# A hybrid SSD, MLA and expert trunk: last weight pieces by token block, the norm's root on ScalarE, gate products and angles elsewhere

## The chip, the cores and the metric

The kernel runs on one core of a Trainium2 chip. The time is device microseconds of one execution; three runs gave 1702.69, 1702.69 and 1695.53 us, median 1702.69. Lines (L557) are lines of the kernel before. PE is TensorE, DVE VectorE, ACT ScalarE, POOL GpSimd and SP the queue that issues the weight loads.

## The reference

A trunk of two layers on 256 tokens of width 1024, in float32. Each layer has a token mixer and a channel mixer, each behind an RMS norm with shift and scale from a conditioning vector c, and each added to x through a gate that also comes from c:

```python
for i in range(DEPTH):
    mod = c @ ada_w[i] + ada_b[i]
    shift1, scale1, gate1, shift2, scale2, gate2 = jnp.split(mod[:, None, :], 6, axis=-1)
    h = rms_norm(x, norm1_g[i]) * (1.0 + scale1) + shift1
    y = ssd_mixer(h, ...) if i == 0 else mla_mixer(h, positions, ...)
    x = x + gate1 * y
    h = rms_norm(x, norm2_g[i]) * (1.0 + scale2) + shift2
    y = swiglu(h, ...) if i == 0 else moe_swiglu(h, router_w, ...)
    x = x + gate2 * y
```

The first layer has an SSD mixer and a dense SwiGLU of width 2816; the second has multi-head latent attention (MLA), whose rotary embedding takes sines and cosines of the positions, and a top-2-of-8 expert SwiGLU of width 3584.

## The kernel before, in words

The tokens are two blocks of 128 (NB = 2). Every weight matrix is loaded once, in chunks of 1 MB into three slots (`raw`); SP issues the loads in one fixed order (`stream`, L250 to L283) and waits ahead of each until the chunk three places before has been used up (L1812 to L1822). A chunk is two *pieces*. So that float32 accuracy is kept, ScalarE writes a rounded high part of each piece (`whi`, `act_split`, L406) and VectorE the rest (`wlo`, `dve_split`, L419); four slots hold split pieces, and three pieces are split ahead (AHEAD). `natural` (L544) makes three products per piece, block and output half: high by high, high by low, low by high. It waits for `lo_ready` and counts `weights_used` up at its end, by which the slot is freed.

Between the weight chunks lie 48 adaLN chunks. VectorE multiplies each by its part of c and adds it up in `acc` (`dve_ada`, L432), in the order of the stream and so in between the splits; its `ada_done` frees the slot. Where eight are added up, TensorE sums over the partitions (`mod`, L490): eight products of one column for each of shift and scale (L500), and for a gate two fills of four wide products with a bias product each (L511, L512), which VectorE copies to `gates` (L1269).

Where one mixer ends and the next begins, the work stands in this order. TensorE ends the output product into four PSUM banks (SSD output L691, SwiGLU output L721, MLA output L804). `residual` (L1298) splits up to three pieces of the next stage, waits for the last piece's `weights_used`, and for each block multiplies by the gate and adds to `xres`. ScalarE squares and sums each block (L949); GpSimd takes mean and power -1/2 (L1724 to L1734); VectorE scales the row (L1276). `norm_to_T` (L516) waits for both blocks and transposes in four fills of two PSUM banks; for each fill, that is a *pair* of 128-row slices, VectorE applies scale and shift to get `hT` (L1287), ScalarE makes the high part `hTh` (L962) and VectorE the low part `hTl` (L1295, `lo_made`). Then TensorE makes the two gate products of the third that is needed later (`mod(2, [1, 2])`, L695, and `mod(5, [1, 2])`, L724), waits for all four pairs and starts the next stage.

That sequence stands three times: behind the SSD output, behind the SwiGLU output, and behind the MLA output, where the router's products follow and no gate products. The SwiGLU is made in six tiles of up to 512 columns; for each, ScalarE takes Silu of the gate side (L1070) and makes the high part of the previous tile's transpose (`aTh`, L1060), and VectorE multiplies (L1473) and makes the low part (L1460). VectorE computes the rotary angles at the start of MLA (L1487 to L1495, eleven small operations), ScalarE their sines (L1090), VectorE the cosines (L1523). MLA's input product takes four pieces (L726), the latent norm and the up-projections follow, then GpSimd's rotation (L1792 to L1773) and attention. In the router, ScalarE's Exp (L1162) stands behind the copies of h (L1159) and ahead of VectorE's gates, the places of the tokens and the gather (L836).

## Time and profile before

| | |
|---|---|
| median of three runs | 1702.69 us |
| profiled execution, its own time | 1703.92 us |
| its span, first to last instruction | 1702.1 us |
| busy: PE, DVE, ACT, POOL | 93%, 82%, 62%, 5% |
| mean granted clock of TensorE | 0.955 |
| chain that ended last: PE, DVE, DMA, ACT | 78%, 9%, 6%, 3% |

The shares are means over stages: the experts, from some 693 us to the end, fill most of them. What a change at an earlier place is worth is read from the chain and the timelines there. A time in a row is in us from the span's start; `x2` counts instructions merged in the row. In the windows, PEclk is the clock that TensorE was granted, 1.00 being 2.4 GHz and 0.50 being 1.2 GHz. PE's transposes and products of float32 leave two records each.

### The profile page before, as it was taken

The numbers are of one execution on the slowest core, as the hardware profiler recorded it, in microseconds if no ns is written. First come the engines' busy times: TensorE is split into PE (matmuls) and PEld (weight loads), VectorE is DVE, ScalarE is ACT, GpSimd is POOL, SyncE is SP. The second block draws the span as 40 slices with busy tenths as digits, with TensorE's granted clock in tenths as the row PEclk, the third lists the DMA queues.
The fourth block names the chain that finished last, engine by engine and source line by source line (L and its number), as shares of the span: only waits on it lengthen the run. The fifth ranks groups of instructions, "written<-read, shape, count | busy, mean of one in ns | idle before, by whom it ended". The sixth has DMA issues, their size and how long they took to land.

```text
span 1702.1 us, 22168 instructions
## 1 busy us (share of the span) xinstructions
PE 1575.5 (93%) x7736; PEld 1325.2 (78%) x7736; DVE 1396.9 (82%) x1547; ACT 1056.5 (62%) x1274; POOL 80.4 (5%) x90
## 2 busy tenths in 40 slices
PE   3999888899997697899999999999999999999996
PEld 2897776778886576788888888888888888888885
DVE  5898677677676764798998998998998998998996
ACT  1564543343332431687887887887887887877873
POOL 0002350000000310000000000000000000000000
PEclk9899889899998797899999999999999999999998
DMA  8468219588793204599999999999999999999992
GB/s 319 125 201 308 85 60 335 184 289 288 246 350 96 99 1 149 191 364 349 358 366 349 357 359 359 352 366 354 348 370 341 364 368 344 358 358 348 367 365 107
DMA packets 146806, 480.69 MB, mean 282 GB/s; under 512 B 8874, under 2 KB 23488, under 8 KB 140608
## 3 DMA queue, kind: packets, MB, share of 16 engines
q1 hardware_dynamic: 142112, 478.69, 76.3%
q10 hardware_dynamic: 4640, 1.30, 0.3%
q8 instruction: 32, 0.52, 0.1%
q14 instruction: 22, 0.18, 0.0%
HBM read 478.92 MB, written 1.05 MB: 282 GB/s over the span
## 4 chain that ended last, share of the span: by engine, by line
PE 78%; DVE 9%; DMA 6%; ACT 3%; POOL 2%; issue 2%; ACTq 0%; DVEq 0%; POOLq 0%
PE bank L557 65%; PE bank L620 3%; PE bank L536 2%; DMA raw<-in_ffn_w_in_dram 2%; PE bank L836 2%; DVE acc L441 2%; DVE wlo L427 2%; ACT whi L415 1%; DMA raw<-in_ssd_w_in_dram 1%; DMA raw<-in_ssd_w_out_dram 1%; DMA raw<-in_ada_w_dram 1%; PE bank L500 1%; DVE hT L1287 1%; PE bank L670 1%; POOL zs L1760 1%
## 5 line engine op out<-in xcount | busy, mean ns | idle before, releaser
L464 DVE TENSOR_TENSOR wlo<-double,whi 128x1024 fp32r<-128x1024 f32 x448 | 530.8, 1221 | 37.8 <-ACT whi L455 25.5
L455 ACT ACTIVATE whi<-double 128x1024 fp32r<-128x1024 f32 x448 | 464.6, 1060 | 87.8 <-PE bank L557 69.9
L557 PE MATMUL bank<-whi,xeTh 128*128 128x512 f32 x896 | 293.8, 398 | 4.3 <-DVE wlo L464 4.3
L557 PE MATMUL bank<-wlo,xeTh 128*128 128x512 f32 x896 | 287.8, 391 | 0.0
L557 PE MATMUL bank<-whi,xeTl 128*128 128x512 f32 x896 | 287.6, 391 | 0.0
L464 DVE TENSOR_TENSOR wlo<-more_raw,whi 128x1024 fp32r<-128x1024 f32 x224 | 266.9, 1222 | 16.1 <-ACT whi L455 8.4
L415 ACT ACTIVATE whi<-raw 128x1024 fp32r<-128x1024 f32 (+1 forms) x142 | 145.6, 1050 | 206.6 <-DMA raw<-in_ffn_w_in_dram 56.0
L455 ACT ACTIVATE whi<-more_raw 128x1024 fp32r<-128x1024 f32 x224 | 235.6, 1062 | 53.1 <-PE bank L557 51.0
L427 DVE TENSOR_TENSOR wlo<-raw,whi 128x1024 fp32r<-128x1024 f32 (+1 forms) x142 | 170.6, 1226 | 84.5 <-ACT whi L415 84.0
L557 PEld LDWEIGHTS bank<-whi,xeTl 128*128 128x128 f32 x896 | 168.8, 188 | 36.2
L557 PEld LDWEIGHTS bank<-wlo,xeTh 128*128 128x128 f32 x896 | 168.8, 188 | 35.3
L557 PEld LDWEIGHTS bank<-whi,xeTh 128*128 128x128 f32 x896 | 165.3, 189 | 38.0 <-DVE wlo L464 7.2
L557 PE MATMUL bank<-whi,eTh 128*128 128x512 f32 x448 | 140.3, 394 | 0.0
L557 PE MATMUL bank<-wlo,eTh 128*128 128x512 f32 x448 | 138.1, 390 | 0.0
L557 PE MATMUL bank<-whi,eTl 128*128 128x512 f32 x448 | 138.0, 389 | 0.0
L557 PE MATMUL bank<-whi,hTh 128*128 128x512 f32 (+1 forms) x272 | 105.5, 388 | 6.2 <-DVE wlo L427 6.2
L441 DVE SCALAR_TENSOR_TENSOR acc<-raw,c_cols,acc 128x2048 f32<-128x2048 f32 x42 | 99.4, 2367 | 9.1 <-DMA raw<-in_ada_w_dram 8.5
L557 PE MATMUL bank<-wlo,hTh 128*128 128x512 f32 (+1 forms) x272 | 104.0, 382 | 0.0
L557 PE MATMUL bank<-whi,hTl 128*128 128x512 f32 (+1 forms) x272 | 103.9, 382 | 0.0
L557 PEld LDWEIGHTS bank<-wlo,eTh 128*128 128x128 f32 x448 | 84.1, 188 | 17.7
L557 PEld LDWEIGHTS bank<-whi,eTl 128*128 128x128 f32 x448 | 84.1, 188 | 17.7
L557 PEld LDWEIGHTS bank<-whi,eTh 128*128 128x128 f32 x448 | 82.3, 188 | 15.9 <-DVE wlo L464 0.3
(313 smaller groups left out, 2009.1 us busy)
## 6 DMA issues: line engine op xcount, KB each, us to landing
double<-in_moe_w_in_dram SPq DMA_DIRECT2D x80, 2048.0 KB, 8.1
more_raw<-in_moe_w_in_dram SPq DMA_DIRECT2D x32, 2048.0 KB, 7.7
double<-in_moe_w_out_dram SPq DMA_DIRECT2D x32, 2048.0 KB, 9.7
raw<-in_ada_w_dram SPq DMA_DIRECT2D x48, 1024.0 KB, 5.1
more_raw<-in_moe_w_out_dram SPq DMA_DIRECT2D x24, 2048.0 KB, 9.3
raw<-in_ffn_w_in_dram SPq DMA_DIRECT2D x22, 1024.0 KB, 6.0
raw<-in_ssd_w_in_dram SPq DMA_DIRECT2D x20, 1024.0 KB, 5.4
raw<-in_ffn_w_out_dram SPq DMA_DIRECT2D x11, 1024.0 KB, 5.7
```

What stands on the lines that cost most here:

```text
L415: act.activation(piece_tile(whi, p, stream[s][1]), half_of(raw, s % RAW_SLOTS, p % 2, stream[s][1]), ACT.Copy).then_inc(hi_ready, 1)
L427: dve.tensor_tensor(piece_tile(wlo, p, stream[s][1]), half_of(raw, s % RAW_SLOTS, p % 2, stream[s][1]), piece_tile(whi, p, stream[s][1]).b ...
L441: dve.scalar_tensor_tensor(acc[:, :], w_k, c_k, acc[:, :], ALU.mult, ALU.add).then_inc(ada_done, 1)
L455: act.activation(whi[:, p % SPLIT_SLOTS, :], moe_raw(j), ACT.Copy).then_inc(hi_ready, 1)
L464: dve.tensor_tensor(wlo[:, p % SPLIT_SLOTS, :], moe_raw(j), whi[:, p % SPLIT_SLOTS, :].bitcast(F32), ALU.subtract).then_inc(lo_ready, 1)
L500: last = pe.matmul(t[:, i:i + 1], acc[:, (h * KD + k) * P:(h * KD + k + 1) * P], ones[:, 0:1], start=True, stop=True)
L536: last = pe.transpose(t[:, i * P:(i + 1) * P], v, ident)
L557: last = pe.matmul(view, xx, ww[:, kk * width + c0:kk * width + c1], start=(k == 0 and i == 0), stop=(k == ktot - 1 and i == 2))
L620: last = pe.matmul(bank[ch % 2 * 2 + i][:, 0:SEQ], ww, xx[:, k, :], start=(k == 0 and j == 0), stop=(k == KD - 1 and j == 2))
L670: last = pe.matmul(bank[b][:, h * HDIM:(h + 1) * HDIM], decay[:, b, h, :], xdt[:, b, h * HDIM:(h + 1) * HDIM], start=True, stop=True)
L836: last = pe.matmul(t[:, j * P:(j + 1) * P], h2n[:, b, k * P:(k + 1) * P], place_m[:, b, :], start=(b == 0), stop=(b == NB - 1))
L1287: ins = dve.tensor_scalar(hT[:, k, :], src[:, j * SEQ:(j + 1) * SEQ], modc[:, l, sub, 0, k:k + 1], modc[:, l, sub, 1, k:k + 1], ALU.mult, ...
```

## The change

Five things are changed. (1) The last two pieces of the SSD, SwiGLU and MLA output products are taken together, block by block (`last_two`): both pieces for block 0, then both for block 1; the residual of block 0 waits for block 0 alone. Both pieces' low parts must be there first. VectorE and ScalarE split two pieces of the next stage ahead of the residual and the norm, where they split three. (2) In the three norms behind them the mean and root are ScalarE's Sqrt, and VectorE takes the reciprocal; the first norm stays as it was. A Sqrt of one column ahead of the last pieces brings its table in. (3) The gate products leave `norm_to_T`. Those of the first layer follow the SSD output's last piece, into banks 1 and 2; those of the second follow MLA's last up-projection, into banks 6 and 7; ScalarE copies both. (4) The first products of SwiGLU and MLA wait for hTl pair by pair. (5) The angles and sines are made in the SwiGLU's tile 1, the cosines in tile 2, and the router's weights are loaded behind the norm ahead of the SwiGLU, into a place of their own.

```diff
@@ -513,7 +517,19 @@
                         last.then_inc(*n.made(t_full))
-        def norm_to_T(src, between=None, split=True):
+        def gate_products(third, half, outs):
+            pe.wait_ge(ada_done, KD * (third + 1))
+            for i, t in enumerate(outs):
+                for j in range(4):
+                    k = 4 * i + j
+                    o, row = t[:, j * P:(j + 1) * P], third // 3 * 48 + third % 3 * 16 + half * KD + k
+                    pe.matmul(o, ones, acc[:, (half * KD + k) * P:(half * KD + k + 1) * P], start=True, stop=False)
+                    last = pe.matmul(o, ident[0:96, row:row + 1].to_broadcast([96, P]), ada_rows[:, :],
+                                     start=False, stop=True)
+                last.then_inc(gate_full, 1)
+        def norm_to_T(src):
             pe.wait_ge(*n.next(xn_ready, NB))
@@ -524,10 +540,23 @@
                 last.then_inc(*n.made(t_full))
-            if between:
-                between()
-            if split:
-                pe.wait_ge(*n.next(lo_made, KD // 2))
+        def last_two(p, lhs, k0, ktot, outs, ready=lambda: None):
+            pe.wait_ge(lo_ready, p + 2)
+            ready()
+            for b, views in enumerate(outs):
+                for i in range(2):
+                    h, l = whi[:, (p + i) % SPLIT_SLOTS, :], wlo[:, (p + i) % SPLIT_SLOTS, :]
+                    xh, xl = lhs(k0 + i, b)
+                    for j, (xx, ww) in enumerate(((xh, h), (xh, l), (xl, h))):
+                        for view, c0, c1 in views:
+                            last = pe.matmul(view, xx, ww[:, c0:c1], start=False,
+                                             stop=(k0 + i == ktot - 1 and j == 2))
+                    if b == NB - 1:
+                        last.then_inc(weights_used, 1)
+                if b == 0:
+                    last.then_inc(block0_full, 1)
         def transposes(views):
@@ -685,14 +714,16 @@
         n.skip(y_used)
-        for k in range(EARLY, DI // P):
+        for k in range(EARLY, DI // P - 2):
             if k % 4 == 0:
                 wait_fill(group_fill[k // 4])
             natural(first["ssd_out"] + k, pair(ygTh, ygTl), k, 1, DI // P, D, ssd_outs)
+        last_two(first["ssd_out"] + DI // P - 2, pair(ygTh, ygTl), DI // P - 2, DI // P, ssd_outs)
         mod(2, [0])
-        norm_to_T(xn2, lambda: mod(2, [1, 2]))
+        gate_products(2, 1, bank[1:3])
+        norm_to_T(xn2)
         p = first["ffn_in"]
@@ -705,6 +736,9 @@
                 for k0 in range(0, KD, kc):
+                    if m == 0 and side == 0:
+                        pe.wait_ge(*n.next(lo_made))
+                        pe.wait_ge(gate_ready, 2)
                     natural(p, pair(hTh, hTl), k0, kc, KD, width,
@@ -715,14 +749,16 @@
                                                         for i in range(ffn_tiles[-1][1] // P)])
-        for k in range(FFN // P):
+        for k in range(FFN // P - 2):
             if k % 4 == 0:
                 wait_fill(tile_fill[k // 4])
             natural(first["ffn_out"] + k, pair(aTh, aTl), k, 1, FFN // P, D, wide_outs)
-        norm_to_T(xn2, lambda: mod(5, [1, 2]))
+        last_two(first["ffn_out"] + FFN // P - 2, pair(aTh, aTl), FFN // P - 2, FFN // P, wide_outs)
+        norm_to_T(xn2)
         for q in range(4):
+            pe.wait_ge(*n.next(lo_made))
             natural(first["mla_in"] + q, pair(hTh, hTl), 2 * q, 2, KD, TILE,
@@ -750,6 +786,8 @@
         fills_at["acc_read"] = n.done[id(t_full)]
+        pe.wait_ge(*n.next(dve_read))
+        gate_products(5, 1, ybank)
         for i in range(MH // 2):
@@ -798,13 +837,13 @@
                     natural(first["mla_out"] + k, pair(oTh, oTl), k, 1, MH, D, wide_outs)
-        for k in range(EARLY, MH):
-            if k >= MH - 2:
-                pe.wait_ge(*n.next(lo_made))
+        for k in range(EARLY, MH - 2):
             natural(first["mla_out"] + k, pair(oTh, oTl), k, 1, MH, D, wide_outs)
-        norm_to_T(xn2, split=False)
+        last_two(first["mla_out"] + MH - 2, pair(oTh, oTl), MH - 2, MH, wide_outs,
+                 lambda: pe.wait_ge(*n.next(lo_made, 2)))
+        norm_to_T(xn2)
         wait_fill(n.done[id(t_full)])
@@ -942,12 +981,18 @@
             if first["conv"] < next_piece < first["moe"]:
-                act_split(act, at, next_piece + AHEAD - 1)
+                act_split(act, at, next_piece + 1)
             for b in range(NB):
                 if x_event is not None:
                     act.wait_ge(*n.next(x_event))
-                act.activation(scratch[:, b, :], xres[:, b, :], ACT.Square,
-                               accum_out=small[:, b:b + 1]).then_inc(*n.made(ssq_ready))
+                ins = act.activation(scratch[:, b, :], xres[:, b, :], ACT.Square, accum_out=small[:, b:b + 1])
+                if x_event is None:
+                    ins.then_inc(*n.made(ssq_ready))
+                else:
+                    ins.then_inc(*n.made(sumsq_ready))
+                    act.wait_ge(*n.last())
+                    act.activation(small[:, 2 + b:3 + b], small[:, b:b + 1], ACT.Sqrt, bias=eps[:, 0:1],
+                                   scale=1.0 / D).then_inc(*n.made(std_ready))
             if load:
@@ -970,6 +1015,14 @@
             n.skip(t_drained, k)
+        def sqrt_table():
+            act.activation(eps[:, 1:2], eps[:, 0:1], ACT.Sqrt)
+        def copy_gates(banks):
+            for i in range(2):
+                act.wait_ge(*n.next(gate_full))
+                act.activation(gates[:, 1, i * TILE:(i + 1) * TILE], banks[i][:, :], ACT.Copy).then_inc(gate_ready, 1)
         act.wait_ge(x_landed, 16)
@@ -1046,12 +1099,14 @@
                 skip_fills(1)
+        act.wait_ge(eps_ready, 1)
+        sqrt_table()
         act_split(act, at, first["ssd_out"] + DI // P - 1)
         skip_fills(1)
-        norm(first["ffn_in"], xn2, x_ready)
-        skip_fills(2)
+        norm(first["ffn_in"], xn2, x_ready, lambda: copy_gates(bank[1:3]))
+        act.dma_start(w_router[:, :, :], rows_of(router_w[0], 0, KD, 0, NEXP)).then_inc(router_landed, 16)
         q = first["ffn_in"] - 1
@@ -1069,6 +1124,9 @@
             ins.then_inc(*n.made(gate_read))
+            if m == 1:
+                act.wait_ge(*n.next(trig_in))
+                act.activation(trig[:, 0:2], trig[:, 2:4], ACT.Sin).then_inc(*n.made(trig_ready))
             if m:
@@ -1079,15 +1137,13 @@
         n.skip(t_drained, 2 * len(ffn_tiles) + sum(mod_fills(third) for third in (3, 4)))
+        sqrt_table()
         act_split(act, at, first["ffn_out"] + FFN // P - 1)
         norm(first["mla_in"], xn2, x_ready, lambda: act.dma_start(
             w_kpe[:, :, :], rows_of(mla_w_in[0], 0, KD, 2 * RANK, ROPE)).then_inc(kpe_landed, 16))
-        skip_fills(2)
-        act.wait_ge(*n.next(trig_in))
-        act.activation(trig[:, 0:2], trig[:, 2:4], ACT.Sin).then_inc(*n.made(trig_ready))
         q = first["mla_in"] + 3
@@ -1125,6 +1181,7 @@
                         *n.made(sq_ready))
+                    copy_gates(ybank)
                     act.wait_ge(*n.next(sqrt_in))
@@ -1146,12 +1203,12 @@
         skip_fills(MH)
+        sqrt_table()
         act_split(act, at, first["mla_out"] + MH - 1)
-        norm(first["moe"], xn2, x_ready, lambda: act.dma_start(
-            w_router[:, :, :], rows_of(router_w[0], 0, KD, 0, NEXP)).then_inc(router_landed, 16), split=False)
+        norm(first["moe"], xn2, x_ready, split=False)
         skip_fills(2)
@@ -1272,7 +1329,12 @@
             for b in range(NB):
-                dve.wait_ge(*n.next(rstd_ready))
+                if at_start:
+                    dve.wait_ge(*n.next(rstd_ready))
+                else:
+                    dve.wait_ge(*n.next(std_ready))
+                    dve.reciprocal(small[:, 4 + b:5 + b], small[:, 2 + b:3 + b]).then_inc(*n.made(dve_step))
+                    dve.wait_ge(*n.last())
                 dve.tensor_scalar(dst[:, b, :], xres[:, b, :], small[:, 4 + b:5 + b], None, ALU.mult).then_inc(
@@ -1295,12 +1357,17 @@
                                       ALU.subtract).then_inc(*n.made(lo_made))
-        def residual(q, sub, scratch, banks=bank):
+        def residual(q, sub, scratch, banks=bank, between=None):
             if q + 1 < first["moe"]:
-                dve_split(dve, at, q + AHEAD)
-            dve.wait_ge(weights_used, q + 1)
+                dve_split(dve, at, q + 2)
             for b in range(NB):
+                if b == 0:
+                    dve.wait_ge(*n.next(block0_full))
+                else:
+                    if between:
+                        between()
+                    dve.wait_ge(weights_used, q + 1)
                 for half in range(2):
@@ -1446,11 +1514,9 @@
         residual(first["ssd_out"] + DI // P - 1, 0, xn2, ssd_banks)
-        mod(2, [0])
-        norm(0, 1, xn2, first["ffn_in"])
-        mod(2, [1, 2])
+        norm(0, 1, xn2, first["ffn_in"], lambda: mod(2, [0]))
         q = first["ffn_in"] - 1
@@ -1459,9 +1525,31 @@
                               aTh[:, dst[0], dst[1]].bitcast(F32), ALU.subtract).then_inc(*n.made(t_drained))
+        tr = lambda i: trig[:, i].rearrange("p b f -> p (b f)")
+        def angles():
+            step(dve.tensor_copy(small[:, 6:8], pos_i[:, :]))
...
+        def cosines():
+            dve.wait_ge(*n.next(trig_ready))
...
         for m, (c0, width) in enumerate(ffn_tiles):
             q += KD * width // PIECE
             dve_split(dve, at, q + AHEAD)
+            if m == 1:
+                angles()
+            if m == 2:
+                cosines()
             if m:
@@ -1477,22 +1565,12 @@
         dve_split(dve, at, first["ffn_out"] + FFN // P - 1)
+        dve.wait_ge(gate_ready, 2)
         residual(first["ffn_out"] + FFN // P - 1, 1, xn2)
         norm(1, 0, xn2, first["mla_in"])
-        mod(5, [1, 2])
-        tr = lambda i: trig[:, i].rearrange("p b f -> p (b f)")
...
@@ -1799,12 +1874,9 @@
                        q_nat[:, b, :, NOPE + H2:QK], over(0), over(4), rope_ready if b else pool_step)
-        for phase in range(2 * DEPTH - 1):
-            norm_factors()
-            if phase == 1:
-                pool.wait_ge(*n.next(ssq_ready))
-                rstd(8, 4, 12, 16, RANK)
-                rope()
+        pool.wait_ge(*n.next(ssq_ready))
+        rstd(8, 4, 12, 16, RANK)
+        rope()
     @block.sync
```

## Rows read from the trace of the kernel before

**Rows 1.** The chain that ended last, 280 to 330 us: start, us, what.

```profile
295.04 1.21 DVE xn L1306 x2
299.99 1.16 ACT xn L949 x2
302.15 0.77 DVE xn L1276
304.19 1.90 DVE hT L1287 x4
...
315.63 1.21 DVE acc L438
316.86 7.35 DMA raw<-in_ffn_w_in_dram
```

**Rows 2.** The same chain, 340 to 372 us.

```profile
353.11 0.98 ACT aTh L1060 x2
...
358.58 5.42 DMA raw<-in_ffn_w_in_dram
...
366.39 5.75 PE bank L557 x24
```

**Rows 3.** The same chain, 516 to 547 us.

```profile
520.46 1.24 DVE xres L1309
...
529.46 0.77 PE bank L511 x2
...
535.56 10.93 PE bank L557 x48
```

**Rows 4.** Timeline, ACT and DVE, near 679 us: start, us, what [idle before].

```profile
678.62 0.23 ACT L1162 ACTIVATE route<-route 128x2 f32<-128x2 f32 x1
678.95 0.17 DVE L1619 TENSOR_SCALAR route<-route 128x2 f32<-128x2 f32 x1 [1.30 <-ACT route L1162]
```

**Rows 5.** Timeline, DVE and (last row) ACT, 284 to 312 us.

```profile
287.35 2.36 DVE L427 TENSOR_TENSOR wlo<-raw,whi 128x1024 fp32r<-128x1024 f32 x2 [0.64 <-ACT whi L415]
290.81 2.36 DVE L427 TENSOR_TENSOR wlo<-raw,whi 128x1024 fp32r<-128x1024 f32 x2 [1.10 <-ACT whi L415]
...
309.01 1.48 DVE L1295 TENSOR_TENSOR hTl<-hT,hTh 128x512 fp32r<-128x512 f32 x2
...
309.67 1.04 ACT L415 ACTIVATE whi<-raw 128x1024 fp32r<-128x1024 f32 x1
```

**Rows 6.** Lines of ACT: count, busy us, mean ns of one, idle before.

```profile
L1104 ACT ACT_TABLE_LOAD x1 | 1.3, 1283 | 0.0
L1104 ACT ACTIVATE hnorm<-hnorm 128x2 f32<-128x2 f32 x1 | 0.2, 204 | 0.0
```

**Rows 7.** The chain, 380 to 456 us.

```profile
383.91 3.46 PE bank L500 x32
...
449.84 1.68 PE bank L500 x16
...
454.98 0.24 PE bank L512 x2
```

**Rows 8.** Timeline, PE, 524 to 530 us.

```profile
526.96 2.02 PE L524 MATMUL bank<-consts,xn 128*128 128x128 f32 x8 [0.31 <-DVE hT L1287]
```

**Rows 9.** Windows: us, busy PE, PEld, DVE, ACT, POOL, PEclk, DMA, GB/s.

```profile
388.00:389.00 1.00, 1.00 (x4) 0.78 (x3) 1.00 (x2) 0.00 (x0) 0.00 (x0) 0.50 0.00 0
534.00:535.00 1.00, 1.00 (x10) 1.00 (x9) 0.00 (x0) 0.00 (x0) 0.00 (x0) 0.87 0.00 0
668.00:672.00 4.00, 4.00 (x21) 4.00 (x20) 0.24 (x1) 0.00 (x0) 0.00 (x0) 0.50 0.00 0
```

**Rows 10.** Timeline, DVE and ACT, 353 to 354 and 536 to 539 us.

```profile
353.69 1.29 DVE L1460 TENSOR_TENSOR aTl<-bank,aTh 128x512 fp32r<-128x512 f32 x2 [0.30 <-ACT aTh L1060]
...
536.21 0.16 DVE L1487 CAST small<-pos_i 128x2 f32<-128x2 int32 x1
...
538.65 0.31 ACT L1090 ACTIVATE trig<-trig 128x128 f32<-128x128 f32 x1 [7.16 <-DVE trig L1495]
```

More of the change, by code:

```diff
@@ L142, in build @@
     gates = place("gates", [P, 2, D])
+    eps = place("eps", [P, 2])
+    w_router = place("w_router", [P, KD, NEXP], at=16512 + 4 * CONST_AT["upto_all"][0])
     raw_at = top[0]
@@ L341, in build @@
     act_read, dve_read = sem("act_read"), sem("dve_read")
-    gate_ready = sem("gate_ready")
+    gate_full, gate_ready = sem("gate_full"), sem("gate_ready")
+    block0_full, sumsq_ready, std_ready, eps_ready = (sem(s) for s in
+                                                      ("block0_full", "sumsq_ready", "std_ready", "eps_ready"))
     xsT_ready, bc_ready, dt_ready, decay_ready = sem("xsT_ready"), sem("bc_ready"), sem("dt_ready"), sem("decay_ready")
@@ L767, in _ @@
         pe.wait_ge(*n.next(act_read))
-        pe.wait_ge(*n.next(dve_read, 2))
+        pe.wait_ge(*n.next(dve_read))
+        pe.wait_ge(gate_ready, 4)
         wait_fill(n.done[id(t_full)])
@@ L1461, in split_T @@
                               aTh[:, dst[0], dst[1]].bitcast(F32), ALU.subtract).then_inc(*n.made(t_drained))
+        tr = lambda i: trig[:, i].rearrange("p b f -> p (b f)")
+        def angles():
+            step(dve.tensor_copy(small[:, 6:8], pos_i[:, :]))
+            for b in range(NB):
+                step(dve.tensor_scalar(trig[:, 5, b, :], const("inv_freq"), small[:, 6 + b:7 + b], None, ALU.mult))
+            step(dve.tensor_scalar(tr(4), tr(5), 1 / (2 * np.pi), ROUND, ALU.mult, ALU.add))
+            step(dve.tensor_scalar(tr(4), tr(4), -ROUND, None, ALU.add))
+            for part in TWO_PI:
+                step(dve.scalar_tensor_tensor(tr(5), tr(4), -part, tr(5), ALU.mult, ALU.add))
+            step(dve.tensor_scalar(tr(2), tr(5), PI_IN, -PI_IN, ALU.min, ALU.max))
+            dve.tensor_scalar(tr(3), tr(2), 0.5, None, ALU.mult).then_inc(*n.made(trig_in))
+        def cosines():
+            dve.wait_ge(*n.next(trig_ready))
+            step(dve.tensor_tensor(tr(4), tr(1), tr(1), ALU.mult))
+            step(dve.tensor_scalar(tr(4), tr(4), -2.0, 1.0, ALU.mult, ALU.add))
         for m, (c0, width) in enumerate(ffn_tiles):
@@ L1520, in _ @@
                                   ALU.subtract).then_inc(*n.made(lo_made))
-        dve.wait_ge(*n.next(trig_ready))
-        step(dve.tensor_tensor(tr(4), tr(1), tr(1), ALU.mult))
-        step(dve.tensor_scalar(tr(4), tr(4), -2.0, 1.0, ALU.mult, ALU.add))
         dve.wait_ge(*n.next(sqrt_ready))
```

17 lines of the change are left out of this document (5 added, 12 removed).

## The prediction

> **What bounds the kernel now.** I read the chain that ended last first, then timelines of its stretches by engine, the windows with the granted clock, and the lines for the cost of single operations. From 693 us on, the experts' products hold the chain almost without a break and the change doesn't touch them; what it touches lies in three joints, where one product's end, the residual, the norm and the transposes stand one behind the other and TensorE waits.
>
> Joint 1 (SSD output to SwiGLU) [rows 1] is to be read as a line: residual of two blocks from 295.04, the second block's sum of squares from 299.99 to 301.15, the scaled row from 302.15, hT from 304.19. It doesn't end with TensorE: behind hTl come two gate products with their copies, a split, the adaLN accumulation at 315.63 and the load issued at 316.86. A load frees the slot for the load after next only through ScalarE and VectorE, and the chain runs through four such loads, up to 358.58, before TensorE waits for a piece and takes the chain back at 366.39 [rows 2]. So joint 1 is worth what comes off the *load at 316.86*, not what comes off TensorE's first product. Joint 2 (SwiGLU output to MLA) ends otherwise: the gate products stand directly ahead of MLA's input products at 535.56 [rows 3]. Joint 3 (MLA output to the router) repeats joint 2's first half and then hangs on a chain of small operations behind one Exp [rows 4].
>
> **Part 1, the last two pieces by block.** TensorE now needs both pieces' low parts before it starts the two. At joint 1 the second is ready at 289.71 (first of [rows 5]), so block 0 is complete at 289.73 + 2.73 = 292.5 and block 1 at 295.2 (a piece is 10.93/4 = 2.73 us at the full clock (last of [rows 3])). VectorE, with one piece less to split ahead, is free at 293.17 (second of [rows 5]). One block of the residual is half of 295.04 to 299.97, 2.46 us, so block 0 ends at 295.65, block 1 at 298.15, instead of 299.97: **1.8 us**. At joints 2 and 3 the low parts are long there, block 0's residual lies wholly beside block 1's products, and a whole block, 2.46 us, comes off. Bounds: 0 and 2.46 at each.
>
> **Part 2, the root on ACT.** Between the end of the sum of squares and the scaling lie 1.0 us on GpSimd (301.15 to 302.15) [rows 1]. No row shows a Sqrt here; the nearest is 0.204 us for two columns [rows 6]. With a reciprocal of the same size and three handovers of some 0.05 us it is 0.55, a gain of **0.45 us** per joint; bounds 0 (no faster than GpSimd) and 0.6. I take 0.45, as both operations have one column.
> The Sqrt needs its table. Of the three loads put ahead of the pieces, 1.28 us each [rows 6], I cost nothing: ScalarE waits for loads or for used slots there; without that cover each would cost 1.28. One at the MLA norm goes, off the path. But the router's Exp, which found its table loaded, now has a load ahead of it. VectorE waits 1.30 us for exactly this Exp [rows 4], and the gather waits for VectorE: **+1.4 us** at joint 3 (1.28 and a handover; bounds 0, if it could be loaded ahead of the copies of h, and 1.6).
> By the Trainium skill, "ScalarE: Activation LUTs", section "What ACT_TABLE_LOAD costs", a switch is a load of about 1283 ns and a drain of about 1380 ns; by that page joint 3 would lose 2.7, an estimate, and the sum below would be 1.3 smaller. The load's own 1283 ns agrees with [rows 6], whose idle column shows nothing beside it.
>
> **Part 3, gate products into waits.** At joint 1 they follow the eight one-column products. The same sequence stands elsewhere: 1.68 us, then gate products to 455.22 at 0.22 us per pair of records, full clock (last two of [rows 7]). So 295.2 + 1.7 + 3.7 = 300.6 to 300.9, and the scaled rows are there at 302.92 - 1.8 - 0.45 = 300.7. Transposes thus start on time, at the full clock; their first fill takes half of the 1.1 it now takes, and hT starts near 301.6 instead of 304.19 (2.6). ScalarE's gate copies fit before the first hTh. Behind hT, hTl ends 6.3 us later, near 307.9 (now 310.49 (third of [rows 5])). Then VectorE splits two pieces instead of one, 2.36 us; ScalarE makes the first about 1.05 us after its last hTh (last of [rows 5]), no later than 308.3. The accumulation starts at 310.65 instead of 315.63, and the load leaves 5.0 us earlier: **-5.0 us**. The router's weights go out behind the last hTh, on ScalarE's queue; I cost them at nothing, as the split behind them waits for VectorE's hTl anyway, and at some 0.4 us without that cover.
> In MLA the gate products move behind the last up-projection, where TensorE waits for the query norm longer than they take; what ends that stretch is GpSimd's rotation, which they don't feed. Nothing, or at most their 3.7 us if TensorE were late.
>
> **Part 4, pair by pair.** At joint 2 the transposes end at 528.98 [rows 8]; earlier by 2.46 + 0.45, that is 526.1, and then the first MLA piece needs only the first pair of hTl, made some 0.5 us before. The products take 10.93 us at the full clock, but the engine comes out of rest. Before, the gate products took the slow start: they ran from 529.46 [rows 3] and the clock rose within 534 to 535 (mean 0.87 of that microsecond, so at 534.26 [rows 9]), 4.8 us later. Now the products themselves run at 1.2 GHz so long and do half: 526.1 + 10.93 + 2.4 = 539.4 instead of 546.49, **-7.1 us**. Bounds: -9.5 if the clock is full from the start, +1.5 if all four pieces run at 1.2 GHz. The gate row is nearest, as it too follows the transposes.
> At joint 1 TensorE also starts some 9 us earlier, and I give it nothing: loads, not products, set 316 to 366.
>
> **Part 5, the angles into the SwiGLU.** They leave joint 2's VectorE and ScalarE, which part 4 needed. In tile 1 VectorE computes them behind a split and ahead of the low part of aT; ScalarE waits for them between Silu and aTh, and behind aTh stand the next split, the accumulation and the load at 358.58, all on the chain [rows 2]. VectorE is free at 353.39 (0.30 before 353.69), the angles take 536.21 to 538.62, 2.4 us, the sine 0.3 [rows 10]: aTh starts at 356.15 instead of 353.11, **+3.1 us**. Bounds: 0 (done while VectorE waits for a load anyway) and 3.1.
>
> **Sum.** Joint 1: -5.0 + 3.1 = -1.9. Joint 2: -7.1. Joint 3: -2.46 - 0.45 + 1.4 = -1.5. Together -10.5 us against the profiled execution's 1703.9, which stands 1.2 above the median of the three runs, 1702.7; from the median, **1692.2 us**.
>
> **Rivals.**
> A. *The angles cost nothing*, since the loads, 5 us earlier, let VectorE do them in its waits. For: VectorE has idle time in each round of that chain. Against: it waits there for the very load whose split comes first. -13.6: 1689.1 us.
> B. *The gate products of joint 1 run at 1.2 GHz.* For: after 3.46 us of one-column products (first of [rows 7]) the clock stood at 0.50 in the next stretch (first of [rows 9]). Against: after 1.68 us of them it didn't fall [rows 7]. They would end near 304.4, hT start near 305.3: 3.7 us back. 1695.9 us.
> C. *Joint 1's gain is not passed on*: the loads from 316.86 on take 7.35 us each behind another, and were the queues the bound, they would end where they end now. Against: that load waited for its slot, as the accumulation from 315.63 ends right ahead of it [rows 1]. -10.5 + 5.0 = -5.5: 1697.2 us.
> D. *Slower: the lower clock lasts.* TensorE, no longer kept at work by gate products ahead of MLA, stays at 1.2 GHz through all four MLA pieces, and the same rest holds joint 1's gate products down. For: in joint 3 the clock stands at 0.50 while TensorE is busy all of 668 to 672 (last of [rows 9]). Against: there it did small products and transposes, and large products followed by a rise in every stretch that I read. Joint 1 -5.0 + 3.7 + 3.1 = +1.8, joint 2 +1.5, joint 3 -1.5: +1.8, or 1704.5 us; it decides if the clock is still at 0.50 at 539, and passes 0.5% if it lasts into the up-projections.
> That the change doesn't do what it says can't well be: its new waits and orders stand in the code.
>
> **How the numbers follow.** Forecast 0.56, A 0.15, B 0.11, C 0.10, D 0.05, the rest 0.03. A difference of 0.5%, 8.5 us, is about what a measurement of this kernel can tell from no change, so "faster" is below 1694.2 us. The forecast lies 2 us beyond it; of its 0.56 I put 0.47 there, and A's 0.15: 0.62. Within it: 0.09 of the forecast, B, C, most of D and the rest, 0.35. Slower by over 0.5%: 0.03, from D at its longest. The range takes in A with a full clock at joint 2 (1689.1 - 2.4 = 1686.7) and, above, C with 2 us of unknowns: 1686.5 to 1699.0 us.
>
> **What would show it.** Right: the second residual ending 1.8 us (joint 1) and 2.5 us (2, 3) earlier against the last products; a Sqrt and no GpSimd between Square and scaling; the load behind the first accumulation 5 us earlier against the SSD product's end; the first MLA pieces at 0.50 and the later ones at 1.00; aTh of tile 0 late by 3 us behind the sine; a table load ahead of the router's Exp. Wrong: gate products at half pace in joint 1 (B), TensorE waiting no less at 353 to 366 (C), VectorE done with the angles before its split (A), MLA's input products over 14 us long (D), or a fourth place, outside the joints, that grows.

## The result, and the profile after

The changed kernel takes **1687.2 us** (median of 6 runs, 1681.3 to 1689.0) against 1700.2 us for the kernel before, measured beside it (1695.5 to 1707.7). The ratio is 0.9915, 95% interval 0.9888 to 0.9941, so it is faster by some 10 to 19 us. The forecast was 1692.2 us. The sign is right, but the gain is larger than forecast, and three terms of the sum were mis-sized. (Beside the variants below the kernel before had medians of 1701.2 to 1703.1 us, so the gain may be some us larger still.)

Two single profiles can't be subtracted here. The profiled execution after takes 1681.3 us (span 1679.5), 22.6 us below the profiled one of before, and 4.5 us of that lie ahead of the first joint: TensorE ends the SSD output at 290.1 us instead of 294.6. In eighteen profiles of the two kernels and their variants that end falls anywhere between 288 and 301 us, with no order by kernel. So everything below is measured from one joint to the next: **S** from the last product of the SSD output to the last of the SwiGLU output (joint 1 and the whole SwiGLU), **J2** from there to the last of MLA's four input pieces, **M** from there to the last of the MLA output, **J3** from there to the experts' first product. Three profiles of each kernel (the repeats took 1707.4 and 1701.3 us before, 1696.9 and 1683.8 after), in us:

```
            S      J2     M      J3    | first load  4th load  (issue, behind the SSD output's end)
before    222.0   29.8  106.2   40.2   |   22.2       64.0
before_2  225.4   29.1  105.7   40.1   |   21.4       63.9
before_3  226.6   27.6  104.6   39.5   |   21.8       61.9
after     217.8   21.0  106.6   35.7   |   16.2       60.3
after_2   223.1   20.7  106.2   35.8   |   16.1       59.8
after_3   218.4   21.6  107.0   35.9   |   16.2       59.4
means      -4.9   -7.8   +1.1   -4.2   |   -5.6       -3.4
```

Together -15.8 us, against -13.0 between the medians. The forecast for these places: -1.9, -7.1, 0 and -1.5. (First and 4th load: those behind the stage's first four accumulations, which stand at 316.86 and 358.58 in [rows 1, 2].)

S has to be split once more. Its spread lies in its last part: the SwiGLU output's products take 60.5, 63.2 and 66.1 us from first to last before, 61.5, 66.4 and 62.5 after, with no order by kernel. Up to the SwiGLU's last input product, where the one-column products of [rows 7] start (449.84), S takes 155.2, 155.9 and 154.1 us before and 150.0, 150.3 and 149.6 after. That is **-5.1** where -1.9 was forecast, and it is clear of the spread.

**Joint 1** in the chain of waits after (start, us, what):

```profile
290.12 1.68 PE bank L504 x16
291.80 0.33 PE bank L527 x2
...
295.25 0.22 PE bank L528 x2
295.48 0.61 PE bank L540 x4
...
296.19 1.90 DVE hT L1349 x4
...
305.11 1.21 DVE acc L442
306.33 7.19 DMA raw<-in_ffn_w_in_dram
...
344.40 0.21 DVE trig L1539
...
344.63 0.03 ACT trig L1129
...
344.85 1.06 ACT aTh L1115 x2
...
350.40 5.43 DMA raw<-in_ffn_w_in_dram
...
358.23 5.86 PE bank L586 x24
...
440.08 1.68 PE bank L504 x16
```

This answers to [rows 1, 2]. The gate products follow the one-column products at 0.22 us a pair and end just as the second scaled block is there. The transposes' first fill takes 0.61 us instead of 1.13, and hT starts 6.1 us behind the product's end instead of 9.6. The granted clock is 1.00 all the way to 30 us behind that end, in all three profiles after; before, it was 0.50 from 5 to 16 us behind it. The load of the first accumulation leaves 16.2 us behind that end instead of 22.2. In tile 1 the angles and the sine stand ahead of aTh, and the load behind them has lost part of the lead: 60.3 us against 64.0. The last row is the end of the input products, 149.96 us behind the SSD output's.

**Joint 2** in the same chain:

```profile
507.92 1.30 DVE xn L1373 x2
509.22 0.02 issue
509.24 1.24 DVE xres L1376
...
510.50 1.16 ACT xn L988 x2
...
511.68 0.30 ACT small L994
...
512.21 0.76 DVE xn L1338
...
515.30 2.02 PE bank L540 x8
517.32 11.54 PE bank L586 x48
```

TensorE's clock there, in the windows of the kernel after (us, busy PE, PEld, DVE, ACT, POOL, PEclk, DMA, GB/s):

```profile
516.00:517.00 1.00, 1.00 (x7) 0.81 (x6) 1.00 (x3) 0.63 (x1) 0.00 (x0) 0.50 0.00 0
517.00:518.00 1.00, 1.00 (x5) 0.83 (x4) 1.00 (x3) 0.31 (x1) 0.00 (x0) 0.55 0.06 16
518.00:519.00 1.00, 1.00 (x6) 0.82 (x5) 1.00 (x3) 0.32 (x1) 0.00 (x0) 1.00 0.00 0
```

One residual block instead of two behind the product, a Sqrt of 0.30 us where GpSimd stood, and MLA's products directly behind the transposes ([rows 3, 8]). They take 11.54 us, not 13.3: the clock is at 2.4 GHz again 1 us after they start (0.3 and 2.3 us in the repeats).

**Joint 3** in the same chain:

```profile
639.79 0.77 DVE xn L1338
...
640.60 1.00 PE bank L540 x4
...
645.85 5.42 PE bank L852 x32
651.27 3.42 PE bank L857 x16
...
661.46 5.36 PE bank L875 x32
```

Two rows of ScalarE's timeline after, at the router's Exp:

```profile
656.79 1.28 ACT L1219 ACT_TABLE_LOAD   x1
658.09 0.21 ACT L1219 ACTIVATE route<-route 128x2 f32<-128x2 f32 x1
```

The transposes start 5.14 us behind the product's end instead of 8.04. The router's Exp has its load in front of it. The router's 32 products take 5.42 us where they took 7.00, and the gather 5.36 where it took 6.6: not fewer instructions, a higher clock.

### The profile page after: what moved, and what is told of

Same layout as the page of the kernel before. It is cut to its first block, busy times and chain, and to the rows that moved or that the text cites. A ratio compares the mean times of both kernels' runs of the same rounds, so it can differ in the third digit from the quotient of the medians.

```text
span 1679.5 us, 22179 instructions
## 1 busy us (share of the span) xinstructions
PE 1560.0 (93%) x7736; PEld 1307.8 (78%) x7736; DVE 1396.0 (83%) x1550; ACT 1064.7 (63%) x1290; POOL 76.5 (5%) x78
## 4 chain that ended last, share of the span: by engine, by line
PE 74%; DVE 9%; DMA 8%; ACT 4%; POOL 3%; issue 2%; SPq 0%; DVEq 0%; ACTq 0%
PE bank L586 60%; PE bank L649 3%; DVE acc L445 2%; DMA raw<-in_ffn_w_in_dram 2%; DVE wlo L431 2%; PE bank L565 2%; PE bank L875 2%; DMA raw<-in_ada_w_dram 2%; ACT whi L419 2%; DMA raw<-in_ffn_w_out_dram 1%; DMA raw<-in_ssd_w_in_dram 1%; PE bank L554 1%; DMA raw<-in_ssd_w_out_dram 1%; PE bank L504 1%; POOL zs L1835 1%
## 5 line engine op out<-in xcount | busy, mean ns | idle before, releaser
L586 PEld LDWEIGHTS bank<-whi,eTl 128*128 128x128 f32 x448 | 84.1, 188 | 17.6
```

The source lines that it names most:

```text
L586: last = pe.matmul(view, xx, ww[:, kk * width + c0:kk * width + c1], start=(k == 0 and i == 0), stop=(k == ktot - 1 and i == 2))
```

## The experiments

Each is the changed kernel with one edit, unless said otherwise. S, J2, J3 stand against 217.8 to 223.1, 20.7 to 21.6 and 35.7 to 35.9 us of the changed kernel, totals against its 1687.2 us; a ratio is against the kernel before, measured beside it. A total tells a variant from the changed kernel (ratio 0.9888 to 0.9941) where the two intervals part: that of 1 does, those of 5, 8 and 10 overlap with it by 0.001 or less, the others by more. "Input part" is S up to the SwiGLU's last input product, 149.6 to 150.3 us in the changed kernel. Each variant has one profile.

**1. Part 1 undone.**

```diff
-        last_two(first["mla_out"] + MH - 2, pair(oTh, oTl), MH - 2, MH, wide_outs, ...)
+            natural(first["mla_out"] + k, pair(oTh, oTl), k, 1, MH, D, wide_outs)
-                if b == 0:
-                    dve.wait_ge(*n.next(block0_full))
+            dve.wait_ge(weights_used, q + 1)
```
(likewise at the other two joints)

> Part 1 undone at all three joints (last two pieces in the old order, the residual after both, one piece more split ahead), all else of the change kept. Against the changed kernel (1687.2 us): the prediction's terms are +1.8 at joint 1 and +2.5 each at joints 2 and 3, +6.8, 1694.0 us. Theory of the rest: TensorE's clock in joints 2 and 3 is the better for the shorter rest ahead of the transposes (5.1 us now, 7.6 then), so beside the +2.5 some +1.8 at joint 2 and +3 at joint 3 come back: SwiGLU-output end to MLA-input end 21.0 to 25.3, MLA-output end to first expert product 35.7 to 41.2, total 1699 us. Rival: the clock is not tied to that rest, 23.5 and 38.2 us, total 1694.

1694.8 us, ratio 0.9964 (0.9944 to 0.9985). First load 17.6 us (+1.4), J2 22.9 (+1.8), J3 40.1 (+4.3). S is 226.2, its input part 157.1: some 7 us longer than in the changed kernel, more than the load's 1.4 explains; why is open. In J3 the transposes start 7.59 us behind the product's end instead of 5.14, the 2.46 us of one residual block to 0.01; most of the rest of J3's loss is the clock: the router's products are back at half speed in the chain,

```profile
655.05 6.99 PE bank L850 x32
662.04 3.52 PE bank L855 x16
```

At joint 2 the clock went the other way (first product +2.3, stretch +1.8). So joint 3 came out as the theory of the rest had it and joint 2 didn't. That the longer rest is the cause isn't shown at joint 3 either: variant 5 has the short rest there and the low clock too.

**2. Part 2 undone.**

```diff
-                    act.activation(small[:, 2 + b:3 + b], small[:, b:b + 1], ACT.Sqrt, ...)
-        sqrt_table()
-                    dve.reciprocal(small[:, 4 + b:5 + b], small[:, 2 + b:3 + b])
+        for phase in range(2 * DEPTH - 1):
+            norm_factors()
```

> Part 2 undone (root on GpSimd again, no Sqrt, no table loads for it), all else kept. Against the changed kernel (1687.2 us): by the prediction +0.45 at each joint and -1.4 at joint 3 for the router's Exp, nothing for the loads ahead of the pieces, together 0.0. Theory from the trace after: the load ahead of the SwiGLU output's first split stood on the path for 1.0 us, so that stage (its first product to its last) goes from 61.5 to 60.5 and the sum is -1.0, 1686.2 us. In joint 3 Exp's load goes: MLA-output end to first expert product 35.7 to 34.7; with the page's drain it would be 33.4.

1691.7 us, ratio 0.9930 (0.9914 to 0.9946): 4.5 above the changed kernel's median, though the intervals overlap; -1.0 or 0 was expected. The root itself is as forecast: the first load leaves 16.4 us behind the product, J2's first product comes 9.47 us behind it instead of 9.09, J3's transposes 5.53 instead of 5.14, so 0.3 to 0.4 a joint. The Exp finds its table (it stands 23.39 us behind the product against 22.63, though the router ended 2.1 us later). But J3 is 37.7: its router's products took 7.00 us, all at 0.50. Both expectations had left the clock out. The SwiGLU output's products took 62.7 us, not the 60.5 that was expected without the load ahead of them.

**3. The angles one tile on.**

```diff
-            if m == 1:
+            if m == 2:
                 angles()
```
(with the sine; the cosines from tile 2 to 3)

> Part 5 moved one tile on: the angles and the sine in SwiGLU tile 2, the cosines in tile 3, all else kept. Theory: in tile 1 they stood ahead of a load that bound, in tile 2 TensorE binds and pieces lie ready, so the SwiGLU input stage (SSD-output end to its last input product) goes from 150.0 to 147.6 us and the total by -2.4 to 1684.8; by the prediction's term -3.1. Rival: tile 2 is bound by loads too and they cost the same there: 150.0 and 1687.2 us. A third: the loads were not what bound, and the stage ends no earlier whatever stands in tile 1.

1689.9 us, ratio 0.9912 (0.9893 to 0.9931). The chain has no angles ahead of the fourth load (SSD output's end at 301.20):

```profile
342.50 2.27 DVE acc L445
344.80 5.41 DMA raw<-in_ffn_w_in_dram
...
355.36 2.36 DVE acc L445
357.74 5.63 DMA raw<-in_ffn_w_in_dram
```

It leaves 56.5 us behind that end, 2.9 to 3.7 us earlier than in the three profiles of the changed kernel: the forecast's 3.1 at the place. But S is 217.4, no different from two of the three, and the input part 149.3, shorter by 0.3 to 1.0 where 2.4 was expected. Most of the gain is gone by the end of the input products, and the total shows none. What the angles cost in all this doesn't tell, as they now stand in tile 2.

**4. Two table loads moved.**

```diff
-        sqrt_table()
+        act_split(act, at, first["ffn_out"] + 9)
+        sqrt_table()
         act_split(act, at, first["ffn_out"] + FFN // P - 1)
 ...
         norm(first["moe"], xn2, x_ready, split=False)
+        act.activation(eps[:, 1:2], eps[:, 0:1], ACT.Exp)
```

> Two table loads moved: the Sqrt's of the SwiGLU output behind its tenth piece instead of ahead of its third split, and a dummy Exp behind joint 3's second Sqrt, where ACT idles 15 us, so that the router's Exp finds its table. All else kept. Theory: -1.0 in the SwiGLU output stage (61.5 to 60.5) and -1.4 in joint 3 (35.7 to 34.3), 1684.8 us. Rivals: the first load cost nothing (61.5); the copies of h between the two Exps drop the table and the load comes back (35.7); a load also drains the engine for another 1.4 us, as the skill's page on activation tables says, and joint 3 gains 2.7 (33.0).

1687.9 us, ratio 0.9909 (0.9887 to 0.9930). The Exp comes 21.3 us behind the product instead of 22.6 to 22.8, and the gather starts 1.3 to 1.4 us earlier, so the copies don't drop the table and the load costs its own 1.28 and no drain. J3 gains only 0.8 of it (35.0), as the gather then meets the lower clock for longer (6.0 instead of 5.3 us). The SwiGLU output's products took 63.2 us, within what they vary by, so what the other load costs can't be seen here.

**5. Part 4 undone.**

```diff
         for q in range(4):
-            pe.wait_ge(*n.next(lo_made))
+            if q == 0:
+                pe.wait_ge(*n.next(lo_made, 4))
```
(likewise SwiGLU's first pieces)

> Part 4 undone: SwiGLU's and MLA's first product wait for all four pairs of hTl, all else of the change kept. The trace after has the fourth low part at joint 2 done at 520.55 us against a first product at 516.97. Theory: MLA's input products end 3.6 us later, or 5 if the clock falls again in the longer rest (SwiGLU-output end to MLA-input end 21.0 to 24.6 or 26.0); at joint 1 the first product moves by 3.8 us and nothing later does, as loads bind there (SSD-output end to SwiGLU's last input product stays at 149 to 151). Total 1690.8 to 1692 against 1687.2 us. Rival: joint 1 pays too, 153 to 154 and 1695 us.

1693.5 us, ratio 0.9955 (0.9931 to 0.9980). J2 26.4, +5.3 us: the first product 3.6 later, and in the chain the 48 products then take longer (TensorE rested once more ahead of them, and the clock stood at 0.50 for their first 5 us):

```profile
521.81 13.70 PE bank L586 x48
```

At joint 1 the first product also comes 3.7 us later, and the first load leaves at 16.05 us as before. The input part is 152.5, 2 to 3 us longer, between the 149 to 151 that was expected and the rival's 153 to 154; but variant 6, whose joint 1 is the changed kernel's, has 152.0. So whether pair by pair is worth something there is not settled. In J3, which this edit doesn't touch, 37.8: the same instructions, transposes at 5.13 us as ever, and the router's products at 7.0 us.

**6. Idle matmuls in the rests.**

```diff
         last_two(first["mla_out"] + MH - 2, ...)
+        for _ in range(4):
+            pe.matmul(ybank[0][:, :], ident, hT[:, 0:2, :].rearrange('p k t -> p (k t)'), start=True, stop=True)
```
(likewise at joint 2; three into bank[0] ahead of the gather)

> Eleven idle matmuls of 512 columns added, four in the rest of joint 2, four in that of joint 3, three ahead of the expert gather, whose results nobody reads; all else of the change kept. Theory of the clock: they hold TensorE's granted clock up, joint 3's router products go from 5.4 us (partly at 0.50) to about 3.6, the gather from 5.3 to about 3.3, MLA-output end to first expert product 35.7 to 31 us, joint 2 20.98 to 20; total 1681.5 against 1687.2 us. Rival: the clock falls whatever TensorE does there, 35.7 us and 1687.2; or the fillers stand ahead of the transposes, each at the lower clock, and cost up to 3 us at each place: 1690.

1684.3 us, ratio 0.9893 (0.9854 to 0.9931), J2 19.9, J3 33.6: joint 2 gained 1.1 us, as the theory had it, joint 3 2.1 of 4.7. Windows of joint 3 (product's end 638.66; columns as above):

```profile
640.00:643.00 3.00, 2.10 (x5) 0.57 (x3) 2.22 (x5) 1.47 (x4) 0.00 (x0) 1.00 0.97 326
643.00:646.00 3.00, 1.48 (x11) 1.25 (x12) 2.17 (x5) 0.00 (x0) 0.00 (x0) 1.00 0.98 386
646.00:650.00 4.00, 2.60 (x22) 2.12 (x20) 3.62 (x7) 0.00 (x0) 0.00 (x0) 1.00 0.52 212
650.00:654.00 4.00, 4.00 (x25) 4.00 (x25) 1.17 (x6) 0.00 (x0) 0.00 (x0) 0.61 0.01 4
654.00:660.00 6.00, 5.78 (x24) 5.17 (x23) 2.99 (x14) 3.42 (x6) 0.00 (x0) 0.50 0.00 0
```

The clock stays at 1.00 through the rest and the transposes, and falls to 0.50 in the middle of the router's small products (648.33 to 653.01), in which TensorE has no gap.

**7, 11, 12. Half the bytes of the SwiGLU's loads** (the second half of each load's columns is left out), in the changed kernel, in the kernel before, and in the changed one with the angles one tile on.

```diff
+            if piece_chunk[first["ffn_in"]] <= s < piece_chunk[first["mla_in"]]:
+                ... dst, view = the first half of the columns
             sp.dma_start(dst, view).then_inc(raw_landed[s % RAW_SLOTS], 16)
```

> Left out: the second half of the columns of every weight load from SwiGLU's first to its last (half the bytes, the old contents stand in the rest), all else of the change kept. Asked: what binds between joint 1 and joint 2. Theory: there the loads bind (the chain runs through them, and two profiles of one kernel differ there by 5 us, 217.8 and 223.1), so SSD-output end to SwiGLU-output end falls to what TensorE is busy plus the joint, 207 to 211 us, and the total to some 1677. Rival: the splits and accumulations that release the slots bind, or TensorE does, and it stays at 217 or more.

> Left out: the second half of the columns of every weight load from SwiGLU's first to its last, now in the kernel before; to be set beside the changed kernel with the same edit (SSD-output end to SwiGLU-output end 210.8 us). Theory: with the loads out of the way TensorE's own gain at joint 1 shows whole, 18.5 against 8.5 us to the first product less 0 to 3 for the angles, so the kernel before needs 218 to 221 us there, where with whole loads the two differ by some 3.5. Rival: the gain of joint 1 is lost in the stage itself, to splits or accumulations, and the kernel before needs 213 to 215.

> Left out: the same half of those loads, in the changed kernel with the angles one tile on. Theory: with short loads nothing waits for the angles in either tile, SSD-output end to SwiGLU-output end 210.8 as with the angles in tile 1. Rival: the angles cost their time whatever the loads do, 207.5 to 208.5 us.

The chain at both ends of S in the changed kernel: the one-column products start at the end of the SSD output's last product, the residual at the end of the SwiGLU output's.

```profile
289.95 1.68 PE bank L504 x16
...
500.76 1.30 DVE xn L1373 x2
```

The same places in the kernel before, where a residual stands at either end:

```profile
291.96 1.30 DVE xn L1306 x2
...
505.17 1.30 DVE xn L1306 x2
```

And in the changed kernel with the angles one tile on:

```profile
299.00 1.68 PE bank L504 x16
...
506.91 1.30 DVE xn L1373 x2
```

The totals are 1680.9 us (four runs), 1693.0 and 1681.1 (one each). S is 210.8, 213.2 and 207.9 us; the output's products take 60.1 us in all three, so all of the difference lies in the input part. With whole loads 7 to 12 us of the changed kernel's S are thus the loads', and with short ones what is left of joint 1 after the angles is **-2.4 us**, and the angles cost **2.9** in tile 1 against tile 2. I had expected the kernel before at 218 to 221, as TensorE's first product comes some 10 us earlier in the changed one; that theory fell, and with short loads the sizes of the forecast's terms (-1.9, 3.1) stand. With whole loads, which the forecast was made for, the input part gives -5.1 net. The expectation that short loads would hide the angles fell too: ScalarE's and VectorE's own work, not only the load, stands between one slot and the next.

**8. Part 3 undone.**

```diff
-        gate_products(2, 1, bank[1:3])
         norm_to_T(xn2)
+        gate_products(2, 1, bank[1:3])
 ...
-        norm(first["ffn_in"], xn2, x_ready, lambda: copy_gates(bank[1:3]))
+        norm(first["ffn_in"], xn2, x_ready)
+        copy_gates(bank[1:3])
```
(likewise at joint 2)

> Part 3 undone: the gate products stand behind the transposes again in joints 1 and 2, their copies behind the last hTh on ACT; all else of the change kept. Theory at joint 2: they take the slow start, 6.1 us as before, ahead of MLA's products, SwiGLU-output end to MLA-input end 20.8 to 26.9 us. At joint 1 by the prediction's terms transposes out of rest start hT 0.5 to 1 us later, and the copies stand 1.3 us in front of the next split: the first load behind SSD-output's end leaves 0.5 to 2 us later (16.1 to some 17.5 us). Total 1694 to 1695 against 1687.2 us. Rival: nothing at joint 1, 1693.3; or the products of MLA run at the full clock behind them and the price is 3.7, 24.5 us.

1694.3 us, ratio 0.9950 (0.9932 to 0.9968). J2 24.3, close to the rival's 24.5: MLA's first product comes 3.75 us later behind the gate products, and MLA's products behind them ran at the full clock. First load 19.7 us, +3.5, more than expected, and the input part is 156.6. The transposes start 1.1 us later; the chain shows the rest: ScalarE's split waits behind the gate copies in its queue, and these for TensorE,

```profile
309.75 0.24 PE bank L528 x2
310.01 0.39 ACT gates L1025
...
310.50 1.07 ACT whi L419
```

**9, 10. Together**: edits 3, 4 and 6 (two idle matmuls ahead of the gather instead of three); 10 also has a dummy Silu.

```diff
         act.activation(route[:, 6, :, 0:1], ..., ACT.Exp).then_inc(*n.made(exp_ready))
+        act.wait_ge(*n.last())
+        act.activation(eps[:, 1:2], eps[:, 0:1], ACT.Silu)
```

> Three of the earlier edits together: angles in tile 2, both table loads moved, idle matmuls in the rests (four, four, and two ahead of the gather). Theory: joint 2 19.9 us, joint 3 33.6 less the Exp's load, 32.5 us, so -1 and -3.2 against the changed kernel; between joints 1 and 2 nothing, as loads bind: 1683.0 against 1687.2 us. Rival: with the gather asked for earlier, the idle matmuls ahead of it run at the lower clock and stand in its way, joint 3 33.6 or more, 1684.3.

> The kernel of the row above with a dummy Silu behind the router's Exp, where ACT waits 6 us for the gather, so that the load of 1.28 us ahead of the experts' first split finds its table there. Theory: MLA-output end to first expert product 1.3 us less than there, 31.2 us, total 1681.7. Rival: the table is loaded again where the loop begins, whatever stands ahead of it, 32.5 and 1683.0.

Nine: 1684.0 us, ratio 0.9903 (0.9873 to 0.9934), J2 19.9, J3 34.5, again with the router at 7.0 us in the profile. Ten: **1678.5 us**, ratio 0.9866 (0.9839 to 0.9892), J2 19.9, J3 31.3, the fastest of all. Of the 5.5 us between the two medians 3.2 lie between their joints 3 in the profiles; of these, 2.4 are the router at the higher clock (4.6 us); the Silu's own share is that the experts' first split starts directly behind xeTh and not 1.3 us later. Up to the SwiGLU's last input product the two, with the angles in tile 2, take 149.8 and 149.3 us. ScalarE's timeline of the tenth at this place:

```profile
657.68 0.23 ACT L1228 ACTIVATE route<-route 128x2 f32<-128x2 f32 x1
657.93 1.28 ACT L1230 ACT_TABLE_LOAD   x1
...
666.87 2.94 ACT L459 ACTIVATE whi<-double 128x1024 fp32r<-128x1024 f32 x3
```

**The repeats.**

> The kernel before once more, for a second profile. If the stretch ahead of the joints differs by chance, SSD-output end falls anywhere between 288 and 301 us, while the joints repeat: SSD-output end to SwiGLU-output end 222.0, then 29.8 to MLA's input end, 106.2 to MLA-output end, 40.2 to the first expert product, each within 1 us (the first within 2). Rival: the joints differ as much from one execution to the next as the two kernels do.

> The changed kernel once more, for a second profile. SSD-output end anywhere between 288 and 301 us by chance; then 217.8, 21.0, 106.6 and 35.7 us for the four stretches, the first within 2, the others within 1. Rival: the clock of joint 3 is a matter of chance, and the last is 40.

> A third profile of the kernel before. SSD-output end to SwiGLU-output end 222 to 225.4 us as in the first two, to MLA-input end 29.1 to 29.9, to MLA-output end 105.7 to 106.3, to the first expert product 40.1 to 40.3. Rival: the stretch of loads is as wide here as in the changed kernel (217.8 to 223.1) and overlaps with it.

> A third profile of the changed kernel. The four stretches 217.5 to 223.1, 20.6 to 21.0, 106.1 to 106.8, 35.6 to 35.8 us. Rival for the last: 37.8, as in the kernel with part 4 undone, where the same instructions met the lower clock.

They are in the table above. J3 repeats to 0.7 us in either kernel, J2 to 0.9 and 2.3 us; S repeats to no better than 5 us, but its input part to 1.7 before and 0.7 after. The second profile of the changed kernel overlaps with the first of before there, as the rival for before_3 had it.

## Why the forecast fell short

- **Part 1** was right: at joint 3 the transposes start 2.90 us earlier with the Sqrt, where 2.46 + 0.45 were forecast; undoing it alone gives 2.45. At joint 1's load it is worth 1.4, not 1.8.
- **Part 2**: 0.3 to 0.4 a joint for 0.45. (The row taken as the nearest, L1104, is itself a Sqrt; with one column it took 0.30 and the reciprocal 0.17, together with the handovers the 0.55 that was forecast.) The Exp's load cost 1.3 to 1.4, as forecast. By the Trainium skill, "ScalarE: Activation LUTs", section "What ACT_TABLE_LOAD costs", a drain of about 1380 ns would have come on top. Here the Exp starts 0.02 us behind the load, and taking the load away brought the gather 1.3 to 1.4 us forward. One of the loads ahead of the pieces stood in the chain ahead of a split of the SwiGLU output's pieces. With short loads those products take 60.1 us with it and without it, so there it costs nothing, as forecast; with whole loads a cost would not show in a stretch that varies by 5 us.
- **Part 3** was right: full clock, 0.22 us a pair, and the first load at 16.1 to 16.2 us behind the product where the forecast had 311.86 - 295.2 = 16.7. It is worth 3.5 of those 5.6 us, and 3.2 more at joint 2. Rival B is out.
- **Joint 1** is the first term that was mis-sized: the sum "-5.0 + 3.1 = -1.9" came out at -5.1 up to the SwiGLU's last input product. Its first step was right, as the first load shows (-5.6). The step that failed is that **Part 5**'s 3.1 us would stay in the stage: they are there at the fourth load (2.9 to 3.7 against variant 3), but the end of the input products moves by only 0.3 to 1.0 when the angles leave tile 1. With short loads they stay (2.9). Where whole loads give them back, and what the angles still cost in tile 2, is open. So rival A fell where it was put, as VectorE didn't do the angles in its waits, but its -5.0 net is nearer to what was measured. Rival C is out: the gain is passed on to the input products' end. Single profiles of variants 4 and 6, with the same joint 1, have 150.5 and 152.0 there, so -3 to -5 is a fair reading.
- **Part 4** is the second. The step "the products themselves run at 1.2 GHz so long and do half", 4.8 us long and 2.4 us dear, took its length from the gate row of before. Measured from the transposes' end, the products took 11.5, 11.2 and 12.2 us in the three profiles after, against 10.93 at the full clock: 0.3 to 1.2 lost, not 2.4, as the clock stayed at 0.50 for 0.3 to 2.3 us of them, not for 4.8. The kernel before was no firm ground either: in its third profile the clock came back some 5 us sooner, and J2 was 27.6 instead of 29.8. Rival D is out.
- **Joint 3** is the third: "-2.46 - 0.45 + 1.4 = -1.5" came out at -4.2. Its terms are measured at -2.90 and +1.3 to 1.4, as forecast, but the sum held everything behind them at its old duration. In the first profiles the router's products (-1.6) and the gather (-1.3) ran at a higher clock. [rows 9] had shown 0.50 there, and I used that row against rival D alone, not for what a higher clock could give back at joint 3. Why the clock was higher there is open.
- Outside the joints M grew by 1.1 us, which the forecast had put at nothing.

So the miss is some 3 us at joint 1, most of it a cost of the angles that the stage gave back, and two clock terms, 1.2 to 2.1 us at joint 2 and 2.7 at joint 3, less 1.1 in M. Added up over the stretches the profiles show a gain of some 16 us and the medians one of 13.0; the sizes of the terms carry that uncertainty.

## What to carry to other kernels

A joint between two large products cost twice here: the wait, and the slower clock of the small work after it; so a sum for a shorter joint needs a second price for every TensorE row behind it, taken from rows at both clock levels. Where loads bind, read a gain or a cost at the load that it moves and again at the end of the products that the loads feed: here -5.6 us at the first load was -5.1 at that end, but 3 us at the fourth was only some 0.7. When a stretch repeats badly, look for the part of it that varies: here the spread lay all in the output's products. Anchor the comparison at the ends of products, since single profiles differed by up to 13 us ahead of the first joint; and put the load of an activation table where the engine idles anyway, which brought the gather 1.3 to 1.4 us forward for the Exp and was part of the fastest version.

## What the runs showed of the hardware that was not expected

The same instructions at the same distance from the last large product met two clocks. In joint 3 the router's 32 products took 7.0 us in every profile of the kernel before, and 5.4 us or so in the changed kernel's three profiles, but 7.0 again in variant 5, whose joint 3 is the same. Something earlier goes with it: in the profiles with 7.0 us the MLA output's own products (from the first to the last) took 22.7 to 22.8 us at the full clock, in the ten with 5.5 us or less 23.5 to 23.8, the first 1 to 2 us of it at 0.50; the variant with part 2 undone is the one exception (23.4 and 7.0). This is also what M's +1.1 us goes with. What ties the two together is open. Idle matmuls kept the clock at 1.00 through the rests, yet it fell to 0.50 later, in the router's 8-column products, which follow one another without a gap.
